# Expert gate at the scatter's addition, last expert by output halves, final norm by quarters

**Trace summary.** How to read it: one execution, slowest core, us unless ns; L and a number is a source line. 1 busy time by engine, 2 the same in 40 slices (tenths; PEclk the granted TensorE clock), 3 DMA queues, 4 the chain that set the end, 5 groups by cost and what they waited for, 6 DMA issues and landing times.

```text
span 1476.6 us, 19682 instructions
## 1 busy us (share of the span) xinstructions
PE 1415.0 (96%) x6618; PEld 1178.1 (80%) x6618; DVE 1164.6 (79%) x1349; ACT 995.0 (67%) x1254; POOL 1.6 (0%) x13
## 2 busy tenths in 40 slices
PE   5988999989988999999999999999999999999995
PEld 5867788878678888888788888878888888888884
DVE  5785555466775987998799799789979879988995
ACT  4474444344654887877787777777868877878783
POOL 0000000000000000000000000000000000000000
PEclk9999999999996999999999999999999999999998
DMA  8505545473165998999699899879979989997960
GB/s 292 191 23 189 188 171 177 151 260 115 58 228 185 367 383 313 366 376 383 253 383 378 310 372 386 335 292 399 383 290 386 381 307 363 381 389 284 399 237 30
DMA packets 155445, 419.05 MB, mean 284 GB/s; under 512 B 4992, under 2 KB 10880, under 8 KB 147456
## 3 DMA queue, kind: packets, MB, share of 16 engines
q1 hardware_dynamic: 155392, 418.45, 76.1%
HBM read 417.39 MB, written 1.05 MB: 283 GB/s over the span
## 4 chain that ended last, share of the span: by engine, by line
PE 90%; DVE 4%; issue 2%; ACT 1%; DMA 1%; SPq 1%; DVEq 0%; ACTq 0%
PE psum L1231 27%; PE psum L1233 27%; PE psum L1232 27%; PE psum L1393 2%; PE psum L1458 2%; DVE w_lo L827 1%; DMA raw<-in_w_in 1%; PE psum L1352 1%; PE psum L1272 1%; PE psum L1376 1%; DVE x L1154 0%; PE psum L1362 0%; PE psum L1309 0%; PE psum L1301 0%; PE psum L1509 0%
## 5 line engine op out<-in xcount | busy, mean ns | idle before, releaser
L827 DVE TENSOR_TENSOR w_lo<-raw,w_hi 128x1024 fp32r<-128x1024 f32 (+2 forms) x454 | 528.4, 1208 | 125.6 <-ACT w_hi L552 122.4
L552 ACT ACTIVATE w_hi<-raw 128x1024 fp32r<-128x1024 f32 (+2 forms) x454 | 463.0, 1048 | 150.9 <-PE psum L1233 139.4
L827 DVE TENSOR_TENSOR w_lo<-arena,w_hi 128x1024 fp32r<-128x1024 f32 x336 | 392.7, 1220 | 28.5 <-ACT w_hi L552 25.8
L552 ACT ACTIVATE w_hi<-arena 128x1024 fp32r<-128x1024 f32 x336 | 345.8, 1059 | 47.7 <-PE psum L1233 44.9
L1231 PE MATMUL psum<-w_hi,g_hi 128*128 128x512 f32 x896 | 355.6, 397 | 4.5 <-DVE w_lo L827 4.5
L1233 PE MATMUL psum<-w_hi,g_lo 128*128 128x512 f32 x896 | 350.0, 391 | 0.0
L1232 PE MATMUL psum<-w_lo,g_hi 128*128 128x512 f32 x896 | 349.7, 390 | 0.0
L1231 PE MATMUL psum<-w_hi,y_hi 128*128 128x512 f32 x536 | 209.3, 390 | 2.5 <-DVE y_lo L1002 2.5
L1233 PE MATMUL psum<-w_hi,y_lo 128*128 128x512 f32 x536 | 208.8, 390 | 0.0
L1232 PE MATMUL psum<-w_lo,y_hi 128*128 128x512 f32 x536 | 208.6, 389 | 0.0
L1231 PEld LDWEIGHTS psum<-w_hi,g_hi 128*128 128x128 f32 x896 | 169.7, 189 | 38.6 <-DVE w_lo L827 5.4
(11 more groups left out here) (175 smaller groups left out, 927.3 us busy)
## 6 DMA issues: line engine op xcount, KB each, us to landing
raw<-in_moe_w_gate SPq DMA_DIRECT2D x28, 2048.0 KB, 9.2
raw<-in_moe_w_up SPq DMA_DIRECT2D x28, 2048.0 KB, 9.8
arena<-in_moe_w_up SPq DMA_DIRECT2D x28, 2048.0 KB, 9.9
arena<-in_moe_w_down SPq DMA_DIRECT2D x28, 2048.0 KB, 9.5
arena<-in_moe_w_gate SPq DMA_DIRECT2D x28, 2048.0 KB, 9.7
raw<-in_moe_w_down SPq DMA_DIRECT2D x28, 2048.0 KB, 9.2
raw<-in_w_in SPq DMA_DIRECT2D x6, 2048.0 KB, 15.5
raw<-in_ffn_w_gate SPq DMA_DIRECT2D x5, 2048.0 KB, 7.8
```

Of the source, the lines that this page charges most:

```text
L552: sc.activation(dst, src, ACT.Copy).then_inc(hi_ready, 1)
L827: ve.tensor_tensor(lo, src, hi, ALU.subtract).then_inc(lo_ready, 1)
```

**Timings so far.**

- median of 3 runs: 1474.83 us (1474.65 to 1477.2)
- span of the profiled execution: 1476.6 us
- TensorE (PE) busy: 1415.0 us (96%)
- VectorE (DVE) busy: 1164.6 us (79%)
- ScalarE (ACT) busy: 995.0 us (67%)
- last matmul of the last expert's output starts / ends: 1459.95 / 1460.34 us
- last row quarter of the final norm ends: 1473.56 us

**Computes.**

```python
for e in range(N_EXPERTS):
    ye = swiglu(t, w_gate[e], w_up[e], w_down[e]).astype(jnp.float32)
    y = y + combine[:, e:e + 1] * ye
...
return rmsnorm(x, norm_final)

def swiglu(h, w_gate, w_up, w_down):
    return (jax.nn.silu(h @ w_gate) * (h @ w_up)) @ w_down
```

**Change tried.**

1. `turn_pick` has the two transposes only; the two matmuls that gathered the slots' gates are gone, and so is ScalarE's copy of them. `y_hi` and `y_lo` are split from the output without a factor; each of the four additions to `x` multiplies by the token's gate (`share`).
2. In the last expert the seventh step's activations are transposed after two of the four chunks of the step before's down product, into a half of the `aT` tiles of their own. The last down product is worked by output halves: all four chunks into bank 5, then all four into bank 6, with the scatter matmuls of the first half ahead of the last chunk.
3. The final norm (`ending`) takes sums of squares on ScalarE by quarters after each addition, multiplies `x` by the gain on VectorE by quarters, and scales each whole row tile (128x1024) last. Each tile is stored when it is scaled.
4. ScalarE reads the flag ahead of the experts. On ScalarE and VectorE the test is turned round: `If(some_over == 0)` holds the ending, `Else` holds the second pass and its own ending.

```diff
-                        sc.activation(y_hi[:, half * 512:(half + 1) * 512], bank[5 + half], ACT.Copy,
-                                      scale=slot_gate[:, 0:1]).then_inc(y_hi_ready, 1)
+                        sc.activation(y_hi[:, half * 512:(half + 1) * 512], bank[5 + half], ACT.Copy).then_inc(y_hi_ready, 1)
+
+                def y_out_last():
+
+                    for half in range(2):
+                        sc.wait_ge(y_summed, 2 * (e0 // EXPERTS) + half + 1)
+                        sc.activation(last_hi[:, half * 512:(half + 1) * 512], bank[5 + half], ACT.Copy).then_inc(y_hi_ready, 1)
...
-            experts(MOE_UNIT, MOE_TILE, DENSE_STEPS, DENSE_STEPS * TOKS, 0)
+            def ending(e0):
+
+                for g in range(4):
+                    t, half = g % 2, g // 2
+                    sc.wait_ge(scatter_added, (e0 + EXPERTS) * 4 + g + 1)
+                    sc.activation(arena[:, g * 512:(g + 1) * 512], x[:, t, half * 512:(half + 1) * 512], ACT.Square, scale=D ** -0.5,
+                                  accum_out=sum_parts[:, t, half:half + 1]).then_inc(part_squared, 1)
+                for t in range(TOKS):
+                    sc.wait_ge(row_summed, t + 1)
+                    sc.activation(norm_sd[:, t:t + 1], mean_sq[:, t:t + 1], ACT.Sqrt, bias=eps_t[:, 0:1]).then_inc(row_sd, 1)
+
             sc.wait_ge(flag_ready, 1)
             some_over = sc.value_load(over_i[0:1, 0:1], min_val=0, max_val=1)
-            with sc.If(some_over == 1):
+            experts(MOE_UNIT, MOE_TILE, DENSE_STEPS, DENSE_STEPS * TOKS, 0)
+            root_table()
+            with sc.If(some_over == 0):
+                ending(0)
+            with sc.Else():
                 experts(MOE_UNIT + EXPERTS * EXPERT_UNITS, MOE_TILE + EXPERTS * EXPERT_TILES,
                         DENSE_STEPS + EXPERTS * STEPS, DENSE_STEPS * TOKS + EXPERTS * STEPS, EXPERTS)
-                sc.wait_ge(x_added, 8)
-            root_table()
-            norm(4)
+                root_table()
+                ending(EXPERTS)
...
-                        ve.scalar_tensor_tensor(out=y_lo[:, part], in0=bank[5 + half], scalar=slot_gate[:, 0:1],
-                                                in1=y_hi[:, part].bitcast(F32), op0=ALU.mult, op1=ALU.subtract).then_inc(y_lo_ready, 1)
+                        ve.tensor_tensor(lo[:, part], bank[5 + half], hi[:, part].bitcast(F32), ALU.subtract).then_inc(y_lo_ready, 1)
+
+                def add_part(e, g):
+                    ve.wait_ge(scattered, (e + e0) * 4 + g + 1)
+                    t, half = g % 2, g // 2
+                    xs = x[:, t, half * 512:(half + 1) * 512]
+                    ve.scalar_tensor_tensor(out=xs, in0=bank[SCATTER_BANKS[g]], scalar=col(share, t, e), in1=xs,
+                                            op0=ALU.mult, op1=ALU.add).then_inc(scatter_added, 1)
...
+            def ending(e0, add_part):
+
+                ve.wait_ge(gain_loaded[0], 48)
+
+                def with_gain(g):
+                    t, part = g % 2, slice(g // 2 * 512, (g // 2 + 1) * 512)
+                    ve.wait_ge(scatter_added, (e0 + EXPERTS) * 4 + g + 1)
+                    return ve.tensor_tensor(h[:, t, part], x[:, t, part], gain[0][:, part], ALU.mult)
+
+                def row_sum(t):
+                    ve.wait_ge(part_squared, 3 + t)
+                    ve.tensor_tensor(mean_sq[:, t:t + 1], sum_parts[:, t, 0:1], sum_parts[:, t, 1:2], ALU.add).then_inc(row_summed, 1)
+
+                def scale_row(t):
+                    ve.wait_ge(row_sd, t + 1)
+                    chain(ve.reciprocal(norm_r[:, t:t + 1], norm_sd[:, t:t + 1]))
+                    ve.tensor_scalar(h[:, t, :], h[:, t, :], norm_r[:, t:t + 1], None, ALU.mult).then_inc(row_scaled, 1)
+
+                add_part(0)
+                add_part(1)
+                with_gain(0)
+                with_gain(1)
+                add_part(2)
+                add_part(3)
+                with_gain(2)
+                row_sum(0)
+                chain(with_gain(3))
+                scale_row(0)
+                row_sum(1)
+                scale_row(1)
...
+            chained = steps_done[0]
+            with ve.If(some_over == 0):
+                ending(0, add_part)
+            steps_done[0] = chained
+            with ve.Else():
...
-                        pe.transpose(bank[5][:, t * P:(t + 1) * P], pick[:, t, :].bitcast(F32), ident[:, :])
-                    for t in range(TOKS):
-                        col = share[:, t, e:e + 1] if isinstance(e, int) else share[:, t, bass.ds(e, 1)]
-                        ins = pe.matmul(bank[5][:, S:S + 1], pick[:, t, :].bitcast(F32), col, start=(t == 0), stop=(t == TOKS - 1))
+                        ins = pe.transpose(bank[5][:, t * P:(t + 1) * P], pick[:, t, :].bitcast(F32), ident[:, :])
...
+                        down(step, 8, 1, (5, 6), FB // P, False, False,
+                             between=(1, (e * STEPS + (STEPS - 3) + (fb0 + 3), 1, (2,), FB // P)))
...
+                def finish_last(e, place, scatter_half):
+
+                    pe.wait_ge(aT_lo_ready, e * STEPS + (tok0 + STEPS))
+                    for half in range(2):
+                        w = slice(half * 512, (half + 1) * 512)
+                        for c in range(FB // P):
+                            pe.wait_ge(lo_ready, place.used(c))
+                            r = place.ring(c)
+                            ins = product(bank[5 + half][:, :], aT[1][0][:, c, :], aT[1][1][:, c, :],
+                                          w_hi[r][:, w], w_lo[r][:, w], False, c == FB // P - 1)
+                            if half == 1 and c < FB // P - 1:
+                                ins.then_inc(unit_used, 1)
+                            if half == 1 and c == 2:
+                                scatter_half(0)
+                        ins.then_inc(y_summed, 1)
```

More of the change, by code:

```diff
@@ L202, in encoder @@
         g_lo = sb("g_lo", [P, KC, P], F32R)
+        last_hi, last_lo = (a[:, :, :].rearrange("p c s -> p (c s)") for a in (g_hi, g_lo))
         y_hi = sb("y_hi", [P, D], F32R)
@@ L206, in encoder @@
         aT_hi, aT_lo = (a[:, :].rearrange("p (c t) -> p c t", c=FB // P) for a in (y_hi, y_lo))
+        aT = [(aT_hi[:, :, 0:P], aT_lo[:, :, 0:P]), (aT_hi[:, :, P:2 * P], aT_lo[:, :, P:2 * P])]
         gain = [sb(f"gain{i}", [P, D]) for i in range(2)]
@@ L313, in encoder @@
         pickT = sb("pickT", [P, TOKS, P], F32R)
-        slot_gate = sb("slot_gate", [P, 1])
+        sum_parts = sb("sum_parts", [P, TOKS, 2])
         psum = ctx.enter_context(nc.psum_tensor("psum", [P, 8, 512], F32))
@@ L360, in encoder @@
         pick_turned, pickT_ready = sem("pick_turned"), sem("pickT_ready")
+        y_summed, part_squared, row_summed, row_sd, row_scaled = (sem("y_summed"), sem("part_squared"), sem("row_summed"),
+                                                                  sem("row_sd"), sem("row_scaled"))
         y_hi_ready, y_lo_ready, scattered, scatter_added = (sem("y_hi_ready"), sem("y_lo_ready"), sem("scattered"),
@@ L503, in _ @@
             for t in range(TOKS):
-                sp.wait_ge(h_ready, parts_before(4) + 2 * (t + 1))
+                sp.wait_ge(row_scaled, t + 1)
                 sp.dma_start(out_v[:, t, :], h[:, t, :]).then_inc(out_stored, 16)
@@ L661, in silu_of, with act_hi @@
                 ins.then_inc(silu_ready, 1)
-            def act_hi(count, toks, banks, chunks):
+            def act_hi(count, toks, banks, chunks, at=0):
                 for t in range(toks):
                     sc.wait_ge(act_turned, count + t + 1)
-                    sc.activation(aT_hi[:, 0:chunks, t * P:(t + 1) * P],
+                    sc.activation(aT_hi[:, 0:chunks, (at + t) * P:(at + t + 1) * P],
                                   bank[banks[t]][:, 0:chunks * P].rearrange("p (c t) -> p c t", c=chunks),
@@ L740, in step0, with steps @@
                     silu_of(place, e * STEPS + (fb0 + 1), 1, FB)
-                def steps(e, place):
+                def steps(e, place, at=0):
                     def step_of(step, n):
@@ L767, in steps @@
                     high(tail, range(2))
-                    act_hi(e * STEPS + (tok0 + STEPS - 1), 1, (2,), FB // P)
+                    act_hi(e * STEPS + (tok0 + STEPS - 1), 1, (2,), FB // P, at)
                     high(tail, [2])
@@ L780, in pair @@
                         here, nxt = place.plus(n * EXPERT_UNITS, n * EXPERT_TILES), place.plus((n + 1) * EXPERT_UNITS, (n + 1) * EXPERT_TILES)
-                        steps(p * PAIR + n, here)
-                        if more or n < PAIR - 1:
+                        last = not more and n == PAIR - 1
+                        steps(p * PAIR + n, here, 1 if last else 0)
+                        if not last:
                             change(p * PAIR + n, nxt)
@@ L785, in pair @@
                             high(nxt, [-1])
-                            y_out(nxt)
+                            y_out_last()
```

(80 more changed lines are left out.)

1 line of the change is left out of this document (removed).

**Effect.** New time over old: 0.9965, so close to no change.

The changed kernel took 1469.99 us (median of 11 runs, 1467.43 to 1473.29) against 1474.83 us (median of 11 runs, 1472.44 to 1478.84). The ratio is 0.9965 with a 95% interval of 0.9952 to 0.9977, which is 5.2 us less (3.4 to 7.1 us). One execution of the kernel before, 2385.87 us at a mean granted clock of 0.649 where its others have 0.976 to 0.984, is left out of every comparison. The profiled execution has a span of 1471.4 us against 1476.6 us.

The account below looks back on a forecast made before the run. TensorE was taken to set the pace in the experts, a chain through all engines the end. Gate matmuls 3.0, last expert 1.4 and tail 1.2 us sum to 5.6 off 1474.8, so 1469.2 us; range 1466.6 to 1472.6 us.

Parts of the forecast that it names:

- Gate matmuls, 8 x 0.37 = 3.0 us: TensorE, each of 8 experts: removing the gate-gathering matmuls saves 0.37 us from their start to the next matmul, 3.0 us.
- the longer additions cost nothing: VectorE's additions in the experts: the gate factor moves into them, where they are off the path.
- Last expert, 1.4 us less, 0.9 us of scatter into the stream: Last expert: earlier transposes remove TensorE's 1.41 us wait; four scatter matmuls inside the stream add 0.9 us.
- The 2.78 us are the fetch of the code that the branch jumps to: VectorE behind its branch after the last expert: the 2.78 us wait is code fetch and goes with fall-through.
- Eleven microseconds from the end of the last expert's output to the last row: Tail: the chain from the last output matmul to the last scaled row takes 11.1 instead of 13.2 us.
- The scaling of a row of 1024 columns: Final norm: each row scaling takes 1.2 us, as the square sum; at half that, 1.2 us less in all.
- The branch was counted with 1.0 us: VectorE in the tail: it splits both halves first, then takes the branch, about 1.0 us, before the additions.
- Three microseconds from the last row to the end: End of the tail: the write took 3.0 us more behind the last scaled row before; the count changed only the chain ahead.
- the exit jump as a danger: VectorE's jump over overflow code, past the write's end: another 2.78 us wait; three such waits in all give 1477.5 us.

Follow-up runs that it names:

- exit behind the write: Changed kernel with ScalarE and VectorE waiting until both row tiles are stored before jumping over the overflow code (also the late exit): 1470.37 us, ratio 0.9973.

**Why the prediction came out as it did.**

The time is lower by 5.2 us (by the ratio) because work and waits left the path in three places, shown by kernels with a part alone or undone:

- **The gate matmuls left TensorE's stream: the largest part, 3.1 us by the trace.** TensorE is without a gap in a quiet expert (one in which no loop turns; in the last such interval it is busy for 123.96 of 123.96 us before and 123.50 of 123.50 us after), so the 0.45 us of the gate matmuls went: interval from one expert's transposes to the next 123.95 before, 123.51 after; 123.51 with the gate part alone on the old kernel; 123.95 again with the matmuls put back and their result unused. Counted: five quiet intervals of 0.45 us, 0.42 us in the last expert, and about 0.1 and 0.3 to 0.4 us at the two turns of the loops (126.25 against 126.15 us and 126.49 to 126.63 against 126.21 us, in executions without a clock drop there). At the turns TensorE waits 1.9 to 2.7 us for VectorE's `w_lo` anyway (2.17 and 2.36 us before, 2.50 and 2.66 us after), so most of what it wins there it waits longer.
- **The end behind the last expert: 3.0 us** (16.3 to 13.3). This is counted from the last matmul of the last expert's output. With the branch alone turned round, the old kernel's tail went from 16.3 to 14.5 us; with it alone turned back, the new one's from 13.3 to 15.1 us. So the fall-through brings 1.8 to 1.9 us of the 3.0. Working the last expert by halves brings 0.5 us, and the gate part alone made the old ending 0.4 us longer. That leaves about 1.1 us for the new order of the final norm, a remainder: no kernel had that order alone.
- **The last expert: 0.8 us** besides its gate. With the last expert worked whole, the stop of 1.41 us is back; that kernel's last expert takes 0.78 us and its tail 0.5 us more.

The sum by the trace is 6.9 us, the measured 5.2 us with an interval of 3.4 to 7.1 us. The profiled execution of after gives 5.2 us because it has one stretch of halved clock more than that of before in the experts, worth 1.1 to 1.9 us. Whether the timed runs also fall 1 to 2 us short for that reason is open. They point that way: the executions with a mean granted clock of 0.979 have medians of 1476.08 us (kernel before, 8 of them, measured at another time) and 1469.89 us (changed kernel, 4), 6.2 us apart. At the two turns the clock fell in 8 of 10 places in the five profiles without gate matmuls and in 3 of 6 in the three profiles with them, too few to say that the change brings it on.

The forecast was 5.6 us, and the measured 5.2 us lie close to it partly by luck: its terms for the work and the waits fell short by 1.3 us in sum (5.6 against 6.9), and the difference in clock hid that. Point by point:

- *Gate matmuls, 8 x 0.37 = 3.0 us.* Right in sum, with two sizes off that cancelled: an undisturbed expert gives 0.45 us, while the two experts with a turn give less. The 0.37 us ran from the gate matmuls' start to the next matmul's; they left out that the gate matmuls started 0.21 us behind the transposes, while without them the expert's own matmul starts 0.14 us behind. That the longer additions cost nothing held inside the experts. At the end the four together took 2.74 instead of 2.49 us; the old ending got 0.4 us longer, 0.3 us of it by a pause of ScalarE ahead of its root whose cause stays open.
- *Last expert, 1.4 us less, 0.9 us of scatter into the stream.* The mechanism was right and the size somewhat low: net 0.5 us predicted, 0.8 measured. The 1.41 us of idle time begin at the end that the trace models for the transposes. From the transposes' start to the next product's it was 2.05 us before and 0.39 us after, so 1.66 us went; the four scatter matmuls in the stream took the 0.9 us that were counted.
- *The 2.78 us are the fetch of the code that the branch jumps to.* That the wait belongs to the jump is shown: 0.09 us with the old norm falling through, 2.78 us again with the new ending jumped to. For the fetch the traces show this much: behind four jumps with no write beside them the first packet of the instruction queues starts 1.0 us after the branch. It is at 1467.10 behind 1466.12 us (kernel before), 1462.44 behind 1461.43 (gate part alone), 1461.82 behind 1460.83 (branch turned back) and 1464.51 behind 1463.52 (exit behind the write), and two or three such packets start before VectorE goes on. Such packets also come where nothing jumps, as at 1461.92 us in the changed kernel; the kernel before has 53 of them in all. That those behind a jump hold the code it jumps to is the author's reading; no trace shows what a packet holds.
- *Eleven microseconds from the end of the last expert's output to the last row.* This step was mis-sized: it took 9.3 us. The scaling of a row of 1024 columns was taken from the square sum, 1.23 us, and took 0.75 us, so each of the two cost about 0.5 us less. The branch was counted with 1.0 us; reading the flag ran beside the second remainder, and the first addition started 0.40 us behind that. For the same 1024 columns VectorE took 0.75 us to scale a row by one factor per partition and 1.22 us for the difference of two tiles that makes `w_lo`, a ratio of 1.6.
- *Three microseconds from the last row to the end.* This is the step that failed: it took 3.95 us. The write itself went from 2.31 to 3.05 us. VectorE and ScalarE, done with the usual ending, jump over the overflow code, and two instruction packets fall into the write, in which two of the 16 DMA engines lag by up to 0.76 us. With both jumps held back until the output is stored the write takes 2.32 us; in all four kernels with no instruction packet inside the write it is 2.31 to 2.32 us, in the four with two or three it is 3.04 to 3.13 us. In one of these, the old kernel with its branch turned round, the two packets come at 1470.22 and 1470.43 us, when VectorE's jump is over (1469.63). The prediction had named the exit jump as a danger, but as time behind the write; VectorE's jump took 3.7 us (1466.69 to 1470.41) and ended 0.6 us before the output's arrival was seen (1471.00). Behind the write, with the output stored, it took 2.8 us (1463.52 to 1466.32). So side by side both were longer, VectorE's jump by 0.9 us and the write by 0.7 us.

So the tail came out 0.9 us better than the forecast, as the chain on VectorE was shorter by 1.8 us than counted and the time from the last row to the end longer by 0.9 us.

**What to carry to other kernels.**

Where one engine runs without a gap, count what a small instruction costs as the distance between its neighbours' starts, with it and without it: here two matmuls of one column each cost 0.45 us, more than the 0.37 us from their start to the next one's. Count a wait in the same way, from start to start: a stop shown with 1.41 us was worth 1.66 us. At a branch put the path that is always taken where the code falls through to: here that took 0.05 to 0.09 us where the jump took 2.78 us. But the jump over the other path then comes at the end, where VectorE's took 2.8 to 3.7 us, and instruction packets may run beside the last transfer (here 3.05 instead of 2.32 us for the write), so ask what it collides with. Differences of 1 or 2 us in 1470 are read stage by stage in the trace, as the timed runs of one kernel here spread over 4 to 11 us.

**What the runs showed of the hardware.**

- A taken jump of VectorE over the second pass cost 2.78 us of waiting, the same number in two different kernels (from 1466.18 and from 1460.89 us on), and 2.80 us in a third. Falling through cost 0.05 to 0.09 us.
- With two or three instruction packets inside the write of the 1 MB output (four kernels) the write took 3.04 to 3.13 us, with none (the other four) 2.31 to 2.32 us. In the changed kernel two of the 16 DMA engines finished up to 0.76 us after the last of the others. VectorE's exit jump took 3.7 us beside that write and 2.8 us behind it.
- At the turn of the expert loops the granted clock of TensorE fell to 0.5 for 3.4 us in some executions and not in others of the same instructions; TensorE stood idle for 1.9 to 2.7 us at the turn, with a drop (2.66 us in the fifth interval of the changed kernel) and without one (2.41 us there with the late exit). Each stretch at 0.5 cost 1.1 to 1.9 us, by the intervals with one against those without, and the timed runs of the changed kernel go with their mean clock: the fastest, 1467.4 us, has 0.981, the slowest, 1473.3 us, 0.977.
